# Positions as one row spread by TensorE, parameters on SyncE's queue, new sequences: a hybrid attention layer on eight cores

## What was changed

Of the positions one row is loaded instead of 128 copies. VectorE turns that row into float32 (`pos`), TensorE multiplies it by a row of ones and so spreads it over the 128 partitions in PSUM (`posb`), and VectorE multiplies it from there by the inverse frequencies; the rest of the old item `rope` follows in the same item `posb`. Parameters and positions are issued by SyncE at the head of its list instead of by GpSimd. The sequences of all engines are new; `rstd` stands ahead of `sk` on TensorE, and SyncE issues parameters, positions, constants and all of x ahead of the first weight. The diff, with the sequences cut to their beginnings:

```diff
@@ -105,7 +105,7 @@
     n + p for n in ("gla", "osum", "spread", "part", "osq", "orst", "mixhi", "ogate", "oms", "onewt", "omix", "omixlo") for p in "01"
 ] + ["win0", "win1", "win2", "win3"]
 NO_PRODUCTS = STATE + [w + n for w in ("exp", "norm") for n in "012"] + """
-    square0 square1 square2 square3 newton h0 h1 h2 h3 h_lo0 h_lo1 h_lo2 h_lo3 rope sine gate_w lowb q_first diff levels0 levels1 levels2 levels3 mult times0 times1 times2 times3
+    square0 square1 square2 square3 newton h0 h1 h2 h3 h_lo0 h_lo1 h_lo2 h_lo3 pos sine gate_w lowb q_first diff levels0 levels1 levels2 levels3 mult times0 times1 times2 times3
     """.split()
 
 SCALED = ["sv", "q0", "q1", "k0", "k1", "r0", "r1", "r2", "r3"]
@@ -125,51 +125,51 @@
 
 ORDER = {
     "sp": """
-        own0 w_0 own1 own2 own3 w_1 consts wkl0 w_2 w_3 cols0a wkl1 cols0b w_4 rows0 wkl2 w2 cols1 wkl3 rows1
-        w_5 window masks wlow w_6 w_7
+        params pos consts own0 own1 own2 own3 w_0 wkl0 w2 w_1 cols0b cols0a w_2 wlow w_3 wkl1 rows0 wkl2 cols1
+        wkl3 rows1 masks w_4 w_5 w_6 window w_7
     """.split(),
     "loads": """
-        params pos
+
     """.split(),
     "pe": """
-        sk rstd sv sq0 Ka_0 rcol sq1 rope_sq0 Kb_0 Ka_1 lowT_0 Kb_1 pre_0 sq2 lowT_1 sq3 pre_1 cum_0 low KXa_0
-        KXb_0 KXc_0 KXd_0 cum_1 rope_sk rope_sq1 Ka_2 k0 Kb_2 KXb_1 score1_0 KXc_1 KXa_1 rope_sq2 rope_sq3
...
+        posb rstd sk sv sq0 sq1 Ka_0 Kb_0 rope_sq0 Ka_1 rope_sq1 rcol lowT_0 Kb_1 pre_0 sq2 sq3 rope_sk lowT_1
+        cum_0 low pre_1 KXc_0 KXb_0 KXa_0 KXd_0 k0 rope_sq3 cum_1 Ka_2 score1_0 Kb_2 KXa_1 KXc_1 KXb_1 svT0
...
     """.split(),
     "act": """
-        h0 square0 w_0 h1 square1 h2 h3 square2 w_1 sk square3 w_2 wkl0 w_3 rstd wkl1 cols_0 sine wkl2 sq0 w2
-        w_4 cols_1 wkl3 rcol rows_0 w_5 Kb_0 lowT_0 sq1 rows_1 Kb_1 w_6 pre_0 gate_w lowT_1 ghi_0 sq2 cols_2
...
+        square0 h0 h1 square1 h2 square2 square3 w_0 wkl0 h3 w_1 cols_0 rstd w_2 w_3 sk wkl1 w2 rows_0 wkl2
+        cols_1 wkl3 sq0 sine sq1 Kb_0 w_4 gate_w lowT_0 rcol w_5 rows_1 Kb_1 pre_0 w_6 ghi_0 sq2 sq3 lowT_1
...
     """.split(),
     "dve": """
-        h_lo0 w_0 h_lo1 h_lo2 h_lo3 w_1 rope rstd w_2 wkl0 wkl1 newton cols_0 sv w_3 wkl2 tables wkl3 cols_1 w_4
-        Kb_0 sine w_5 rope_sq0 Kb_1 w_6 pre_0 gate_w glo_0 rows_0 cum_0 pre_1 cols_2 glo_1 low rows_1 w_7
...
+        pos posb h_lo0 h_lo1 w_0 h_lo2 rstd h_lo3 w_1 wkl0 cols_0 w_2 newton sv wkl1 w_3 tables cols_1 wkl2 wkl3
+        sine Kb_0 rope_sq0 w_4 rope_sq1 w_5 gate_w rows_0 pre_0 Kb_1 rows_1 glo_0 w_6 cum_0 rope_sk pre_1 low
...
     """.split(),
 }
 
@@ -267,7 +267,7 @@
     low_tmp = sb("low_own_hi", [LOW3, MIX], F32R, gt_at)[0]
     kc = sb("k_to_last", [P, 2, OWN], F32, gt_at)[0]
     gg, gg_at = sb("gate_log", [P, 2, MIX])
-    pos_i = sb("positions", [P, KEYS], I32, gg_at)[0]
+    pos_i = sb("positions", [1, KEYS], I32, gg_at)[0]
     low_raw = sb("low_own_raw", [LOW3, MIX], F32, gg_at)[0]
     bm = sb("gate_cumsum_main", [P, 2 * OWN], F32, gg_at)[0]
     bb, bb_at = sb("gate_cumsum", [P, 2, MIX])
@@ -397,7 +397,7 @@
         return sem("filled"), max(FILL[item] for item in PROJ + ["low"])
 
     def frees(item):
-        return "dve" if item.startswith(("rstd", "low", "rope", "span", "gk", "score")) or item in SCALED else "act"
+        return "dve" if item.startswith(("rstd", "low", "rope", "posb", "span", "gk", "score")) or item in SCALED else "act"
 
     TURN = {}
     for engine in ("act", "dve"):
@@ -490,7 +490,7 @@
             queue.dma_start(xo[:, ks], t_in["x_own"].rearrange("p (k n) -> p k n", k=KD)[:, ks]
                            ).then_inc(sem(f"xo_load{part}"), 16)
         elif item == "pos":
-            queue.dma_start(pos_i[:], t_in["pos"].partition_broadcast(P)).then_inc(sem("pos_load"), 16)
+            queue.dma_start(pos_i[:], t_in["pos"].partition_broadcast(1)).then_inc(sem("pos_load"), 16)
         elif item == "wlow":
             queue.dma_start(wl_raw[:], t_in["w_low"].rearrange("p (k n) -> p k n", k=KD)).then_inc(sem("wl_load"), 16)
         elif item == "window":
@@ -554,10 +554,9 @@
             pool.memset(w2_raw[:], 0.0).then_inc(sem("w2_zero"), 1)
             for item in ORDER["loads"]:
                 first_load(pool, item)
-                if item == "pos":
-                    pool.memset(nhalf[:], -0.5)
-                    pool.memset(none[:], -1.0).then_inc(sem("nhalf"), 1)
-                    pool.memset(q0[:], 0.0).then_inc(sem("q_zero"), 1)
+            pool.memset(nhalf[:], -0.5)
+            pool.memset(none[:], -1.0).then_inc(sem("nhalf"), 1)
+            pool.memset(q0[:], 0.0).then_inc(sem("q_zero"), 1)
             pool.wait_ge(sem("nhalf"), 1)
             for i in range(NT):
                 u = i % 2
@@ -666,6 +665,11 @@
                         last = pe.matmul(bank(item)[0:n, j:j + 1], rst[0:1, OFF + t0:OFF + t0 + n], ones[0:1, 0:1],
                                          start=True, stop=True)
                     last.then_inc(done, 1)
+                elif item == "posb":
+
+                    pe.wait_ge(sem("const_load"), 16)
+                    pe.wait_ge(sem("pos_row"), 1)
+                    pe.matmul(bank(item)[:, 0:KEYS], ones[0:1, :], rot[0:1, :], start=True, stop=True).then_inc(done, 1)
                 elif item in PROJ:
                     n = PROJ.index(item)
                     first = 0 if item in ("sk", "sv") else OFF
@@ -1381,12 +1385,15 @@
                                                  in1=rst[:, OFF + OWN:], op0=ALU.mult, op1=ALU.mult).then_inc(sem("z_last"), 1)
                         dve.scalar_tensor_tensor(out=main[:, pair, :], in0=ps[:, 0:OWN], scalar=scale,
                                                  in1=rst[:, OFF:OFF + OWN], op0=ALU.mult, op1=ALU.mult).then_inc(freed, 1)
-                elif item == "rope":
-
+                elif item == "pos":
                     dve.wait_ge(sem("pos_load"), 16)
+                    dve.tensor_copy(rot[0:1, :], pos_i[:]).then_inc(sem("pos_row"), 1)
+                elif item == "posb":
+
+                    dve.wait_ge(*filled("posb"))
                     dve.wait_ge(sem("const_load"), 16)
-                    did(dve.tensor_copy(rot[:], pos_i[:]))
-                    did(dve.tensor_scalar(ang[:], rot[:], const("invf"), None, ALU.mult))
+                    dve.tensor_scalar(ang[:], bank(item)[:, 0:KEYS], const("invf"), None, ALU.mult).then_inc(freed, 1)
+                    dve.wait_ge(freed, turn_of)
                     did(dve.tensor_scalar(cosT[:], ang[:], 1.0 / TWO_PI, ROUNDER, ALU.mult, ALU.add))
                     did(dve.tensor_scalar(cosT[:], cosT[:], -ROUNDER, None, ALU.add))
                     for part in (TP_A, TP_B, TP_C):
```

More of the change, by code:

```diff
@@ L146 @@
-        spread0 spread1 win3 part0 part1
+        posb rstd sk sv sq0 sq1 Ka_0 Kb_0 rope_sq0 Ka_1 rope_sq1 rcol lowT_0 Kb_1 pre_0 sq2 sq3 rope_sk lowT_1
+        cum_0 low pre_1 KXc_0 KXb_0 KXa_0 KXd_0 k0 rope_sq3 cum_1 Ka_2 score1_0 Kb_2 KXa_1 KXc_1 KXb_1 svT0
+        lowT_2 KXd_1 pre_2 k1 q1 cum_2 Ka_3 Kb_3 KXc_2 rope_sq2 lowT_3 KXb_2 KXa_2 KXd_2 pre_3 q0 score0 cum_3
+        Ka_4 Kb_4 score1_1 lowT_4 KXa_3 pre_4 KXb_3 KXc_3 KXd_3 r1 Ka_5 Kb_5 cum_4 r0 svT2 lowT_5 KXc_4 pre_5
+        KXa_4 gk KXb_4 KXd_4 Ka_6 cum_5 Kb_6 r2 KXb_5 KXa_5 KXc_5 KXd_5 svT1 lowT_6 r3 pre_6 Ka_7 v1 Kb_7 cum_6
@@ new lines @@
+        v0 lowT_7 KXb_6 KXc_6 pre_7 KXa_6 KXd_6 v2 cum_7 v3 Ka_8 Kb_8 KXc_7 turn11 KXb_7 KXa_7 lowT_8 KXd_7
+        pre_8 Ka_9 span0 cum_8 Kb_9 vB turn0 KXc_8 KXa_8 lowT_9 KXb_8 KXd_8 pre_9 turn10 Ka_10 Kb_10 cum_9 pv1
+        vA KXc_9 KXa_9 lowT_10 KXb_9 KXd_9 pre_10 score2_0 Ka_11 score2_1 Kb_11 pv0 cum_10 lowT_11 pre_11 span1
+        KXc_10 KXa_10 KXb_10 KXd_10 span2 cum_11 Ka_12 Kb_12 span3 KXc_11 KXb_11 KXa_11 KXd_11 lowT_12 turn20
+        pre_12 span4 Ka_13 span5 cum_12 Kb_13 turn21 lowT_13 KXb_12 pre_13 KXc_12 span6 KXa_12 span7 cum_13
@@ L147 @@
+        KXd_12 span8 KXa_13 KXc_13 KXb_13 KXd_13 pv2 vC S0 S1 intra0 gla0 intra1 gla1 osum0 osum1 win0 win1
+        spread0 win2 spread1 win3 part0 part1
     """.split(),
     "act": """
-        h0 square0 w_0 h1 square1 h2 h3 square2 w_1 sk square3 w_2 wkl0 w_3 rstd wkl1 cols_0 sine wkl2 sq0 w2
-        w_4 cols_1 wkl3 rcol rows_0 w_5 Kb_0 lowT_0 sq1 rows_1 Kb_1 w_6 pre_0 gate_w lowT_1 ghi_0 sq2 cols_2
-        cum_0 w_7 pre_1 w_8 ghi_1 sq3 cum_1 w_9 rows_2 cols_3 Kb_2 lowT_2 pre_2 w_10 ghi_2 rows_3 cum_2 cols_4
@@ L152 @@
[L152 to L156, removed]
@@ L157 @@
-        pre_11 ghi_11 exp2 cum_11 rows_12 Kb_12 cols_13 levels3 lowT_12 pre_12 turn20 ghi_12 rows_13 Kb_13
-        turn21 cum_12 lowT_13 pre_13 ghi_13 cum_13 w_18 silu w_19 sums vC pv2 mix S0 w_20 w_21 osq0 S1 w_22 osq1
-        orst0 w_23 orst1 mixhi0 mixhi1
+        square0 h0 h1 square1 h2 square2 square3 w_0 wkl0 h3 w_1 cols_0 rstd w_2 w_3 sk wkl1 w2 rows_0 wkl2
+        cols_1 wkl3 sq0 sine sq1 Kb_0 w_4 gate_w lowT_0 rcol w_5 rows_1 Kb_1 pre_0 w_6 ghi_0 sq2 sq3 lowT_1
```

(21 more changed lines are left out.)

## The program it belongs to

```python
D_MODEL = 1024; SEQ = 2048; SWA_HEAD_DIM = 64; ROPE_THETA = 500000.0; ROPE_DIM = 16; D_FF = 2816

def rms_norm(x, w):
    xf = x.astype(jnp.float32)
    var = jnp.mean(xf * xf, axis=-1, keepdims=True)
    return (xf * lax.rsqrt(var + RMS_EPS)).astype(x.dtype) * w

def rope_partial(x, positions):
    half = ROPE_DIM // 2
    inv_freq = ROPE_THETA ** (-jnp.arange(half, dtype=jnp.float32) / half)
    ang = positions.astype(jnp.float32)[..., None] * inv_freq
    cos = jnp.cos(ang)[:, :, None, :]
    sin = jnp.sin(ang)[:, :, None, :]
    x1 = x[..., :half].astype(jnp.float32)
    x2 = x[..., half:ROPE_DIM].astype(jnp.float32)
    rot = jnp.concatenate([x1 * cos - x2 * sin, x2 * cos + x1 * sin], axis=-1)
    return jnp.concatenate([rot.astype(x.dtype), x[..., ROPE_DIM:]], axis=-1)

def reference(x, positions, ...):
    h = rms_norm(x, norm1_w[l])
    z = h @ w_in[l]
    g_q, g_k, g_v, g_r, g_low, s_q, s_k, s_v = jnp.split(z, offsets, axis=-1)
    o_gla = gla_mixer(g_q, g_k, g_v, g_r, g_low, gla_gk_w2[l], gla_gk_b[l], gla_norm_w[l])
    o_swa = swa_sink_mixer(s_q, s_k, s_v, positions, swa_sinks[l])
    x = x + jnp.concatenate([o_gla, o_swa], axis=-1) @ w_out[l]
    x = x + conv_ffn(rms_norm(x, norm2_w[l]), w_up[l], conv_w[l], conv_b[l], w_down[l])
    return rms_norm(x, final_norm_w)
```

## Where the time went without the edit

| | |
|---|---|
| median of 3 runs | 452.79 us (451.72 to 453.92) |
| the profiled execution | 451.59 us; span of its slowest core 449.8 us |
| spans of the cores | 441.4 to 449.8 us |
| busy share, TensorE (PE) | 94% |
| VectorE (DVE) | 77% |
| ScalarE (ACT) | 62% |
| GpSimd (POOL) | 11% |
| bytes moved | 69.34 MB, mean 154 GB/s |
| first transfers, KB each | parameters 100.5, positions 192, first constants 260.5, each of four parts of x 384, a weight 512 |

### One profiled run, no edit

One profiled execution on the slowest core, in us unless ns is written; L12 is line 12 of the kernel. 1 busy time (PEld: TensorE's weight loads), 2 busy tenths in 40 slices (PEclk: granted clock), 3 DMA queues, 4 the chain that ended last, 5 costly groups with the idle time before them and its releaser, 6 DMA issues.

```text
span 449.8 us, 8212 instructions; the slowest of 8 cores (441.4 to 449.8 us)
## 1 busy us (share of the span) xinstructions
PE 424.7 (94%) x3146; PEld 394.4 (88%) x3146; DVE 345.3 (77%) x636; ACT 278.8 (62%) x505; POOL 47.3 (11%) x84
## 2 busy tenths in 40 slices
PE   0899999999989999989999999999999999999994
PEld 0799999989989978977889999999999999999993
DVE  1888887698766979977586689787887778778783
ACT  3788835679483876967545667555555556556543
POOL 1004012221402222210003100000000000000001
PEclk9999999999989999989999999999999999999999
DMA  7996345445312222321764645665555555555102
GB/s 211 274 283 226 95 141 140 133 150 189 140 48 95 94 95 95 104 84 49 216 253 150 221 146 187 188 188 187 183 179 181 180 181 187 185 183 185 47 0 93
DMA packets 19938, 69.34 MB, mean 154 GB/s; under 512 B 2234, under 2 KB 2428, under 8 KB 19900
## 3 DMA queue, kind: packets, MB, share of 16 engines
q1 hardware_dynamic: 16044, 55.15, 38.8%
q0 software_dynamic: 3712, 13.41, 9.1%
q10 hardware_dynamic: 144, 0.26, 0.2%
HBM read 67.77 MB, written 1.05 MB: 153 GB/s over the span
## 4 chain that ended last, share of the span: by engine, by line
PE 70%; ACT 9%; DMA 9%; DVE 5%; issue 3%; POOL 2%; SPq 0%; DVEq 0%; ACTq 0%; POOLq 0%
PE kx_ps L593 8%; PE kx_ps L595 8%; PE kx_ps L594 8%; PE own_ps L593 7%; PE own_ps L595 7%; PE own_ps L594 7%; DMA x_rows_raw<-in_x_rows 6%; PE r_ps L593 3%; PE r_ps L595 3%; PE r_ps L594 3%; PE a_ps L593 3%; PE a_ps L595 3%; PE a_ps L594 3%; ACT x_rows_hi L1002 2%; DMA params<-in_params 2%
## 5 line engine op out<-in xcount | busy, mean ns | idle before, releaser
L1288 DVE TENSOR_TENSOR w_split<-w_raw,w_split 128x1024 fp32r<-128x1024 f32 x92 | 111.9, 1217 | 7.6 <-ACT w_split L979 7.3
L593 PE MATMUL own_ps<-h_hi,w_split 128*128 128x258 f32 (+1 forms) x320 | 93.7, 293 | 13.0 <-DVE w_split L1288 13.0
L979 ACT ACTIVATE w_split<-w_raw 128x1024 fp32r<-128x1024 f32 x92 | 96.1, 1046 | 4.1 <-DMA w_raw<-in_stream 4.1
L595 PE MATMUL own_ps<-h_hi,w_split 128*128 128x258 f32 (+1 forms) x320 | 92.7, 290 | 0.0
L594 PE MATMUL own_ps<-h_lo,w_split 128*128 128x258 f32 (+1 forms) x320 | 92.6, 289 | 0.0
L593 PEld LDWEIGHTS own_ps<-h_hi,w_split 128*128 128x128 f32 x320 | 61.9, 194 | 13.6 <-DVE w_split L1288 13.0
L594 PEld LDWEIGHTS own_ps<-h_lo,w_split 128*128 128x128 f32 x320 | 61.8, 193 | 0.5
L595 PEld LDWEIGHTS own_ps<-h_hi,w_split 128*128 128x128 f32 x320 | 61.5, 192 | 0.0
L1233 ACT ACTIVATE conv_gate<-gate_scaled,params 128x256 f32<-128x256 f32 x22 | 13.2, 602 | 36.0 <-DVE gate_scaled L1691 36.0
L594 PE MATMUL kx_ps<-w_split,gated_hi 128*128 128x512 f32 x88 | 34.8, 395 | 0.0
L595 PE MATMUL kx_ps<-w_split,gated_lo 128*128 128x512 f32 x88 | 34.8, 395 | 0.0
(11 more groups left out here) (391 smaller groups left out, 1120.7 us busy)
## 6 DMA issues: line engine op xcount, KB each, us to landing
w_raw<-in_stream SPq DMA_DIRECT2D x92, 512.0 KB, 3.5
x_cols_raw<-in_x_cols POOLq DMA_DIRECT2D x12, 512.0 KB, 5.3
x_rows_raw<-in_x_rows POOLq DMA_DIRECT2D x12, 512.0 KB, 4.5
x_own<-in_x_own SPq DMA_DIRECT2D x4, 384.0 KB, 9.2
wkl_raw<-in_wkl SPq DMA_DIRECT2D x4, 272.0 KB, 12.3
x_rows_raw<-in_x_rows SPq DMA_DIRECT2D x2, 512.0 KB, 9.6
x_cols_raw<-in_x_cols SPq DMA_DIRECT2D x2, 256.0 KB, 14.3
x_cols_raw<-in_x_cols SPq DMA_DIRECT2D x1, 512.0 KB, 11.1
```

Source lines behind the costliest of these rows:

```text
L593: pe.matmul(dst, lhs[0], rhs[0], start=first, stop=False, skip_group_check=check)
L595: return pe.matmul(dst, lhs[1], rhs[0], start=False, stop=last, skip_group_check=check)
L979: act.activation(w_parts[slot(n)][0], w_raws[slot(n)][:], ACT.Copy).then_inc(sem("w_hi"), 1)
L1288: dve.tensor_tensor(lo, w_raws[slot(n)][:], hi.bitcast(F32), ALU.subtract).then_inc(sem("w_lo"), 1)
```

## Timing with the edit

The kernel needs nearly the same time, 0.39% less.

| | before | with the change |
|---|---|---|
| median of 20 runs | 452.02 us | 450.4 us |
| ratio | | 0.9961, 95% interval 0.9943 to 0.9979 |
| span of the slowest and the fastest core in the profile | 449.8, 441.4 us | 450.4, 439.9 us |

The kernel became 0.4% faster, about 1.8 us (0.0039 x 452). 4 us had been forecast. In the one profiled execution the slowest core (now core 4) isn't faster at all, while the fastest core is by 1.5 us.

A forecast was written before the change was run, and what follows sets the result against it. The prediction took TensorE as the bound, with gain only in its idle start: 5 us gained less 1 us for later stalls, 452.8 - 4 = 448.8 us, range 445.5 to 452.8.

The forecast's parts named there:

- TensorE is the bound, and the gain is its idle start: Kernel start: TensorE hardly stops once started, so only its 12.97 us idle before and around its first product can yield gain.
- The keys' projection at 14 to 15.5 us: Start: some 2.47 MB ahead of the first weight make the projection begin at 14 to 15.5 us instead of 12.97.
- Both through at 19 to 21 us, 4 to 6 us gained: Start: keys' projection and mean square both done at 19 to 21 us instead of 24.9, gaining 4 to 6 us.
- The angle chain moves into VectorE's idle start, and the spread costs TensorE 0.3 to 0.6 us: Start: VectorE's chain leaves 18.28 to 23.84 us; the one spreading product costs 0.3 to 0.6 us, saving about 190 KB.
- The new sequences may stall elsewhere, 1 us: Behind the start: later weights and stalls in the new sequences take 1 us off the gain.
- The slow pace of TensorE comes back and eats the gain: After the first weight: late weights stop TensorE, slow pace costs 5 to 6 us, about 454.5 us; slower had chance 0.07.

The follow-up runs named there:

- the new start alone: The changed kernel's loads, spread of positions and order up to about 31 us, all later items in the order of the kernel before: 0.9924 of before, 449.36 us.
- all eight kernels: The kernel before, the changed kernel and the follow-up kernels that vary one of these two; ratios to before from 0.9848 to 1.0114.
- the kernel before with the new late order: The kernel before, but from about 155 us on in the order of the changed kernel: 1.0114 of before, 458.34 us.

## Looking back

### Why the time fell by 1.8 us and not by the 4 us that were forecast

The kernel took 450.4 us against a forecast of 448.8 (445.5 to 452.8), faster by 0.4% with an interval of 0.2 to 0.6%. The time lay within the range and moved the way that was forecast, but the gain was less than half of the 4 us, and it is the sum of larger gains and losses that the forecast did not have.

The main cause of the outcome: the change's new start and its new order up to about 155 us are worth about 6.9 us, and its new late order takes 5.1 us of that back. These are figures of the slowest of eight cores, by which the kernel is timed; for the mean core they are 3.9 and 1.8 us. With the order of the kernel before from about 155 us on, the changed kernel took 0.9848 of the time before instead of 0.9961. Of these 5.1 us, 3.2 lie in the order behind about 200 us: with that part alone put back it took 0.9891. The rest, between 155 and 200 us, rests on two intervals that overlap (0.9818 to 0.9877 and 0.9868 to 0.9914). On the slowest core nearly all of what the end order costs is TensorE's clock: it lost 7.3 us of clock with the new end order and 3.7 us with the old, while the rest of its span is 441.5 and 441.1 us.

Point by point:

- *TensorE is the bound, and the gain is its idle start.* Right for the start's own gain. Before, it stood idle for 12 to 13 us on every core; after, the 16 products of the mean square fill that time, and they start at 8.02 us on the slowest core. With the new start alone the kernel took 0.9924 of the time before, 3.4 us less. A further gain lies in the slow pace at which TensorE begins: the products of the mean square followed one another mostly every 0.64 us up to 13.0 us on the slowest core, and every 0.32 us behind it. Before, it lasted to 17.9 us on the core that was slowest then, and fell on the keys' projection, 0.32 us a product instead of 0.17. The forecast read a granted clock of 1.00 for that stretch, but on these two cores the trace's record of the clock begins only where the pace rises, at 18.0 us before and 13.0 us after, so the 1.00 ahead of it is no measurement.
- *The keys' projection at 14 to 15.5 us.* Too early: 15.7 to 17.5 us. On seven of eight cores the bytes ahead of the first weight were not the limit; ScalarE split that weight as soon as the last square was done (at 13.30 us on the slowest core), with no wait for a transfer, and on the eighth it waited 1.18 us. The term left out was ScalarE's own list of squares and splits ahead of it, which could begin only when x landed, at 7.04 us.
- *Both through at 19 to 21 us, 4 to 6 us gained.* The projection ended at 20.3 us on the slowest core, as forecast, because it ran at 0.17 us per product from its second product on. But that core is the earliest of the eight at the start, and the 24.9 us of before was read on the core that started last. Over the eight cores both were through at 21.0 us, before at 24.1, and with a second projection at 25.3 us, before at 28.2: the lead was 3.0 us, not 4 to 6.
- *The angle chain moves into VectorE's idle start, and the spread costs TensorE 0.3 to 0.6 us.* The chain ended near 12.2 us instead of 23.84. The room for it is in the first 13 us, where VectorE had been busy 2.63 us; the 10.44 of 13 us that the forecast quotes are the stretch that it left. The spread took 1.64 us, but in time in which TensorE had nothing else to do.
- *The new sequences may stall elsewhere, 1 us.* This term was mis-sized, and it hid two of opposite sign. With the new order up to about 155 us added to the new start the kernel took 0.9848 instead of 0.9924, 3.4 us less, part of which is a wait of 1.1 to 2.4 us that only the kernel with the new start alone has. The late part cost 5.1 us. On ScalarE it moved `silu` (the gate's SiLU) from ahead of `sums` (the copy of the prefix's sums) to behind it, and a weight's split to just ahead of `S0` (the first state that TensorE needs).
- *The slow pace of TensorE comes back and eats the gain.* This had been named as the way to a slower kernel, with weights that land late behind the first one as its reason. The clock did fall and did eat a part, but at 165 to 228 us and not for want of early weights. The sum over all timed runs: the slowest core's span less its lost clock went from 445.2 to 441.5 us, 3.7 us; the lost clock rose from 4.9 to 7.3 us. That 3.7 is close to the 4 forecast is luck: its terms are a lead of 3.0 us instead of 5, what the middle order gained and what the late order cost besides clock.

How the end order costs clock is shown up to a point. With the change, on the slowest core, ScalarE runs the SiLU and a weight's split between the sums and the first state; the split waits 1.29 us for its weight, the state comes late, TensorE waits 1.12 us for it, and from 217 to 228 us its granted clock is 0.54 in the mean, 5.1 us lost. In the traces of all eight kernels each of the 8 falls of the clock between 204 and 240 us came right behind a wait of 1.1 us or more for a state, and 7 of the 8 with the new end order. But 6 cores that waited as long kept their clock, and what decides that is open. The old end order alone doesn't take the waits away: TensorE then waits for the second state, which stands behind two other splits, 0.75 us from 200 to 240 us in the mean instead of 0.70. That it had fewer and smaller falls (one of 1.7 us instead of 3.4 and 5.1 us in the profile, 3.7 us of lost clock on the slowest core instead of 7.3 over the timed runs) is measured; why is not shown.

The SiLU with its table loads, 1.28 + 1.07 + 1.28 us, is not what TensorE waited for. On two cores it stands in the same place, the split behind it finds its weight loaded, and TensorE doesn't wait; on the six others TensorE's wait follows the split's wait for its transfer. The Trainium skill, page "ScalarE: Activation LUTs", section "What ACT_TABLE_LOAD costs", has about 1283 ns for the load itself, as the 1.28 us here.

The theory that the late order costs by the sum of its waits fell: with the old order from 155 us on TensorE's waits between 155 and 200 us grew from 2.65 to 3.7 us in the mean, and the kernel got 5 us faster.

The page "TensorE: Matmul & The Clock Gate" of the Trainium skill (its glossary of the profile's throttle metric) puts the penalty at the throttled time times one minus the granted ratio. On the slowest core of the change that gives 5.1 + 3.4 = 8.5 us for its two stretches (217 to 228 and 160 to 180 us), and over its whole span (1 - 0.977) x 450.4 = 10.4 us; one core without such stretches lost (1 - 0.999) x 440.0 = 0.4 us. The trace agrees: the two spans differ by 10.4 us (450.4 to 440.0) and their lost clocks by 10.0.

The three parts of the title apart: the parameters ahead of all else, alone, gave 0.9954, as much as the whole change, but hardly by an earlier first product (28.05 us for two projections and the mean square, before 28.24); why is open, since only 1.1 us less lost clock of the slowest core answers to it. The spread of the positions by TensorE let x land 2.3 us earlier (read on one core) than 128 copies in the same place did; what that is worth at the end was not settled (0.998 without it, 0.9949 to 1.001). The rest is the order of the items.

### What to carry to other kernels

When a change renews all sequences, its stated point is one term of several: compare the order of every stage with the old one, and ask which engine's idle time each moved item leaves and which waited-for result it now stands ahead of. An item that itself waits for a transfer, like a weight's split, is the costly one to put ahead of such a result; an item of the same length that waits for nothing may cost nothing, and the chain of waits tells which of the two it is. With eight cores and the slowest one timed, sum the lost clock of each core beside its work, and take a lead from the mean of the cores and not from the one that happened to be slowest.

### What the runs showed of the hardware

- The granted clock fell to one half in the middle of a kernel whose TensorE is 96% busy, for 1.7 to 5.1 us of lost time at once, on some cores and not on others of the same program (440.0 and 450.4 us in one execution). On all cores in the profile of the kernel before with the new late order it fell near 175 us, behind a wait of 1.7 to 2.6 us.
- Behind waits of TensorE of 1.1 to 1.9 us for ScalarE's state between 211 and 227 us the granted clock fell on 8 of 14 cores; behind shorter waits there it fell on none of 50.
- 128 copies of a row of 1.5 KB (192 KB in all) ahead of x delayed it by 2.3 us on one core, where 192 KB at the 213 GB/s of the first 13 us would be 0.9 us.
